# Attention scores from split operands that are made one pair ahead, and a fused band addition and maximum

## What was changed

Scores are made by three products of fp32r operands: rounded queries by rounded keys, the rest of the queries by rounded keys, rounded queries by the rest of the keys. ScalarE makes the rounded parts of the next pair and VectorE the rests, one piece after each of several units, into buffers for two pairs (for all four pairs in the latent attention, `wide`). The hardware loop over pairs becomes four unrolled copies. Where there is a band, one VectorE instruction adds it, negates the sum, stores it and keeps the minimum, which is the negated maximum; the exponential then reads the stored value with a scale of -1.

```diff
@@ -758,19 +758,24 @@
                     sp.wait_ge(loaded.sem, loaded.done(len(pairs) - 1))
             loaded.advance(len(pairs))
-        def attention(pairs, rows, q_of, k_of, scale, v_of, vdim, store, band=None, k_pair=None, causal=False):
+        def attention(pairs, rows, q_of, k_of, scale, v_of, vdim, store, band=None, k_pair=None, causal=False, wide=None):
             U, AHEAD = 8, 2
             with ExitStack() as ctx:
-                high = P if k_pair else 96
                 probs, probs_t, biased = h[:, 0:4, :], h[:, 4:6, :], h[:, 6:8, :]
-                qs, ks = h_hi_f[0:high, 0:2, :], h_hi_f[0:96, 2:4, :]
+                if k_pair:
+                    more_f, more = sb_both(ctx, "more_operands", [P, 4, S])
+                    q_hi, q_lo = (lambda i: h_hi[:, i % 2 * 2:i % 2 * 2 + 2, :]), (lambda i: h_hi[:, 4 + i % 2 * 2:6 + i % 2 * 2, :])
+                    k_hi, k_lo = (lambda i: more[:, i % 2, :]), (lambda i: more[:, 2 + i % 2, :])
+                else:
+                    q_hi, k_hi, q_lo, k_lo = (lambda i, b=b: b[0:rows, 2 * i:2 * i + 2, :] for b in wide)
                 negmax, den, recip = sb(ctx, "negmax", [P, 2]), sb(ctx, "den", [P, U]), sb(ctx, "recip", [P, U])
                 sc_ps, pt_ps, o_ps = bank[0:2] + bank[6:8], bank[2:4], bank[4:6]
                 scores_left = maxed if band is not None else exped
+                parts = 3 if k_pair else 2
                 def keys(u):
@@ -778,9 +783,8 @@
                 def over_pairs(eng, body):
-                    with eng.Fori(0, pairs - 1) as i:
-                        body(i, False)
-                    body(pairs - 1, True)
+                    for i in range(pairs):
+                        body(i, i == pairs - 1)
                 def ahead(step, i, u, last):
@@ -796,8 +800,11 @@
                             if u == 0:
                                 pe.wait_ge(staged.sem, staged.done(i))
                             pe.wait_ge(scores_left.sem, scores_left.freed(i * U + u, 4))
-                            nc.tensor.matmul(sc_ps[u % 4][:, 0:keys(u)], qs[0:high if k_pair else rows, u % 2, u // 2 * P:u // 2 * P + P],
-                                             k_pair(i)[:, 0:keys(u)] if k_pair else ks[0:rows, u % 2, :], start=True, stop=True).then_inc(scored.sem, 1)
+                            m, own = u % 2, slice(u // 2 * P, u // 2 * P + P)
+                            for n, (q, k) in enumerate(((q_hi, k_hi), (q_lo, k_hi), (q_hi, k_lo))):
+                                keys_of = k(i)[:, 0:keys(u)] if k_pair else k(i)[:, m, :]
+                                last = nc.tensor.matmul(sc_ps[u % 4][:, 0:keys(u)], q(i)[:, m, own], keys_of, start=n == 0, stop=n == 2)
+                            last.then_inc(scored.sem, 1)
                         def turn(i, u):
                             pe.wait_ge(exped.sem, exped.done(i * U + u))
@@ -827,14 +834,23 @@
                     @block.vector
                     def _(dve):
-                        def stage(i):
-                            for m in range(2):
-                                own = slice(m * rows, m * rows + rows) if k_pair else slice(0, rows)
-                                last = dve.tensor_scalar(qs[own, m, :], q_of(i, m), scale, None, ALU.mult)
-                                if not k_pair:
-                                    last = dve.tensor_copy(ks[0:rows, m, :], k_of(i, m))
-                            last.then_inc(staged.sem, 1)
+                        def stage(i, part=None):
+                            for n in range(3) if part is None else (part,):
+                                if n == 2 and not k_pair:
+                                    continue
+                                dve.wait_ge(rounded.sem, rounded.done(i * parts + n))
+                                if n == 0:
+                                    src, hi = (k_pair(i), k_hi(i)) if k_pair else (k_of(i), k_hi(i))
+                                    last = dve.tensor_tensor(k_lo(i), src, hi.bitcast(F32), ALU.subtract)
+                                elif k_pair:
+                                    m = n - 1
+                                    own = slice(m * rows, m * rows + rows)
+                                    last = dve.scalar_tensor_tensor(q_lo(i)[own, m, :], q_of(i, m), scale, q_hi(i)[own, m, :].bitcast(F32), ALU.mult, ALU.subtract)
+                                else:
+                                    last = dve.scalar_tensor_tensor(q_lo(i), q_of(i), scale, q_hi(i).bitcast(F32), ALU.mult, ALU.subtract)
+                                if n == parts - 1:
+                                    last.then_inc(staged.sem, 1)
                         def peak(i, u):
                             b = u % 2
@@ -842,9 +858,8 @@
                             dve.wait_ge(exped.sem, exped.freed(i * U + u, 2))
                             if band is not None:
                                 w0 = (3 - u // 2) * P
-                                dve.tensor_tensor(biased[:, b, 0:keys(u)], sc_ps[u % 4][:, 0:keys(u)], band(i, b)[:, w0:w0 + keys(u)], ALU.add)
-                                dve.drain()
-                                dve.tensor_reduce(negmax[:, b:b + 1], biased[:, b, 0:keys(u)], AX, ALU.max, negate=True).then_inc(maxed.sem, 1)
+                                dve.tensor_tensor_reduce(biased[:, b, 0:keys(u)], sc_ps[u % 4][:, 0:keys(u)], band(i, b)[:, w0:w0 + keys(u)], -1.0, 3.0e38,
+                                                         ALU.add, ALU.min, negmax[:, b:b + 1]).then_inc(maxed.sem, 1)
                             else:
                                 dve.tensor_reduce(negmax[:, b:b + 1], sc_ps[u % 4][:], AX, ALU.max, negate=True).then_inc(maxed.sem, 1)
@@ -857,15 +872,17 @@
                         def pair(i, last):
                             for u in range(U):
                                 ahead(peak, i, u, last)
-                                if u + AHEAD == U - 1 and not last:
-                                    stage(i + 1)
+                                if 2 <= u < 5 and not last:
+                                    stage(i + 1, u - 2)
                                 if u >= 2:
                                     finish(i, u - 2)
                             finish(i, U - 2)
                             finish(i, U - 1)
                         if k_pair:
-                            dve.memset(qs[rows:P, 0, :], 0.0)
-                            dve.memset(qs[0:rows, 1, :], 0.0)
+                            for q in (q_hi, q_lo):
+                                for i in range(2):
+                                    dve.memset(q(i)[rows:P, 0, :].bitcast(F32), 0.0)
+                                    dve.memset(q(i)[0:rows, 1, :].bitcast(F32), 0.0)
                         stage(0)
                         for u in range(AHEAD):
                             peak(0, u)
@@ -878,23 +895,41 @@
                             act.wait_ge(maxed.sem, maxed.done(i * U + u))
                             act.wait_ge(pturned.sem, pturned.freed(i * U + u, 4))
                             act.activation(probs[:, u % 4, 0:keys(u)], biased[:, b, 0:keys(u)] if band is not None else sc_ps[u % 4][:], ACT.Exp,
-                                           bias=negmax[:, b:b + 1], accum_out=den[:, u:u + 1]).then_inc(exped.sem, 1)
+                                           bias=negmax[:, b:b + 1], scale=1.0 if band is None else -1.0, accum_out=den[:, u:u + 1]).then_inc(exped.sem, 1)
                         def copy(i, u):
                             act.wait_ge(pturned.sem, pturned.done(i * U + u))
                             act.wait_ge(mixed.sem, mixed.freed(i * U + u, 2))
                             act.activation(probs_t[:, u % 2, 0:keys(u)], pt_ps[u % 2][:, 0:keys(u)], ACT.Copy).then_inc(pcopied.sem, 1)
+                        def stage(i, n):
+                            if k_pair and i >= 2 and n == 0:
+                                act.wait_ge(scored.sem, scored.done((i - 1) * U - 1))
+                            if n == 0:
+                                last = act.activation(k_hi(i), k_pair(i) if k_pair else k_of(i), ACT.Copy)
+                            elif k_pair:
+                                own = slice((n - 1) * rows, n * rows)
+                                last = act.activation(q_hi(i)[own, n - 1, :], q_of(i, n - 1), ACT.Copy, scale=scale)
+                            else:
+                                last = act.activation(q_hi(i), q_of(i), ACT.Copy, scale=scale)
+                            last.then_inc(rounded.sem, 1)
                         def pair(i, last):
                             for u in range(U):
                                 copy(i, u)
                                 ahead(expo, i, u, last)
+                                if u < parts and not last:
+                                    stage(i + 1, u)
+                        for n in range(parts):
+                            stage(0, n)
```

(7 more changed lines are left out.)

## What the kernel has to compute

```python
# dilated mixture and neighbourhood attention, 8 heads of 64: a bias per (query, key), NEG_INF where masked
s = jnp.einsum('bgnqhd,bgnkhd->bgnhqk', qs, kw).astype(jnp.float32) * (hd ** -0.5) + bias
s = jnp.where(valid[None, None, :, None], s, NEG_INF)
m = jnp.max(s, -1, keepdims=True)
p = jnp.exp(s - m)
...
# latent attention (_mla), 8 heads of 96: no bias
s = jnp.einsum('bhqd,bkhd->bhqk', qblk, k).astype(jnp.float32) * scale
p = jax.nn.softmax(s, -1)
return jnp.einsum('bhqk,bkhd->bqhd', p, v.astype(jnp.float32)).astype(v.dtype)
...
```

## The kernel as it stood

| what | before |
| --- | --- |
| median of 3 runs | 3847.52 us |
| profiled execution, its own time | 3850.01 us |
| its span | 3848.2 us |
| TensorE busy | 3414.9 us (89%) |
| VectorE busy | 2077.8 us (54%) |
| ScalarE busy | 906.6 us (24%) |
| granted clock, mean | 0.945 of full speed |

### Its profile

One profiled execution on the slowest core, in us unless ns is written; L12 is line 12 of the kernel. 1 busy time (PEld: TensorE's weight loads), 2 busy tenths in 40 slices (PEclk: granted clock), 3 DMA queues, 4 the chain that ended last, 5 costly groups with the idle time before them and its releaser, 6 DMA issues. The chain is left out here.

```text
span 3848.2 us, 51274 instructions
## 1 busy us (share of the span) xinstructions
PE 3414.9 (89%) x20984; PEld 2687.6 (70%) x20984; DVE 2077.8 (54%) x2752; ACT 906.6 (24%) x1524; POOL 449.1 (12%) x341
## 2 busy tenths in 40 slices
PE   6977899999588999989978896899989669899998
PEld 4652678877466887778847785688868547578786
DVE  4362544543265444479876674423446564478744
ACT  1141510111033224022243432122020341110104
POOL 1000011100001345200014440000020000000001
PEclk8998999999889999999989998999999889999998
DMA  4201023222401454322210001132222201222222
GB/s 137 70 5 55 0 66 109 82 91 101 112 1 53 146 195 156 108 98 91 96 42 22 3 3 67 66 109 88 88 89 88 91 1 59 94 88 87 76 92 78
DMA packets 204999, 298.63 MB, mean 78 GB/s; under 512 B 26322, under 2 KB 106334, under 8 KB 204670
## 3 DMA queue, kind: packets, MB, share of 16 engines
q1 hardware_dynamic: 204798, 295.76, 23.0%
HBM read 291.42 MB, written 4.32 MB: 77 GB/s over the span
## 5 line engine op out<-in xcount | busy, mean ns | idle before, releaser
L438 PE MATMUL bank<-h_hi_cut,ring_hi_cut 128*128 128x512 f32 x1960 | 775.1, 395 | 70.7 <-DVE ring_cut L546 32.4
L438 PE MATMUL bank<-h_hi_cut,ring_cut 128*128 128x512 f32 x1960 | 768.0, 392 | 0.0
L438 PE MATMUL bank<-h_cut,ring_hi_cut 128*128 128x512 f32 x1864 | 731.5, 392 | 0.0
L487 DVE CAST ring_hi_cut<-ring 128x4096 fp32r<-128x4096 f32 (+3 forms) x89 | 188.0, 2112 | 639.9 <-DMA ring<-in_ffn_w_gu 140.4
L438 PEld LDWEIGHTS bank<-h_hi_cut,ring_hi_cut 128*128 128x128 f32 x1960 | 370.9, 189 | 154.1 <-issue 42.8
L438 PEld LDWEIGHTS bank<-h_hi_cut,ring_cut 128*128 128x128 f32 x1960 | 370.5, 189 | 80.4
L438 PEld LDWEIGHTS bank<-h_cut,ring_hi_cut 128*128 128x128 f32 x1864 | 352.9, 189 | 76.6 <-issue 2.2
L489 DVE TENSOR_TENSOR ring_cut<-ring,ring_hi_cut 128x4096 fp32r<-128x4096 f32 (+3 forms) x89 | 362.0, 4067 | 6.7
L438 PE MATMUL bank<-hidden_cut,ring_hi_cut 128*128 128x512 f32 x848 | 325.3, 396 | 0.0
L330 POOL TENSOR_TENSOR work<-work 128x512 f32<-128x512 f32 x42 | 63.0, 1500 | 1630.0 <-ACT work L314 1628.7
L438 PEld LDWEIGHTS bank<-hidden_cut,ring_hi_cut 128*128 128x128 f32 x848 | 160.0, 189 | 39.8 <-issue 1.2
(11 more groups left out here) (532 smaller groups left out, 5878.9 us busy)
## 6 DMA issues: line engine op xcount, KB each, us to landing
ring<-in_ffn_w_gu SPq DMA_DIRECT2D x44, 1024.0 KB, 7.0
ring<-in_w_in SPq DMA_DIRECT2D x21, 2048.0 KB, 7.7
ada_w<-in_ada_w SPq DMA_DIRECT2D x12, 2048.0 KB, 8.2
ring<-in_w_up SPq DMA_DIRECT2D x22, 1024.0 KB, 6.4
ring<-in_w_ff_in SPq DMA_DIRECT2D x8, 2048.0 KB, 7.8
ring<-in_w_ff_out SPq DMA_DIRECT2D x8, 2048.0 KB, 8.0
ring<-in_ffn_w_down SPq DMA_DIRECT2D x8, 1536.0 KB, 6.5
ring<-in_w_out SPq DMA_DIRECT2D x6, 2048.0 KB, 7.9
```

The lines of the kernel that those rows point to most:

```text
L438: last = nc.tensor.matmul(to, lhs, rhs, start=st and q == 0, stop=sp_ and q == len(parts) - 1)
L487: dve.tensor_copy(high, whole)
```

## Expected

TensorE was taken to set the pace in the attention stages. Score products -20 and -4, double buffer -16, VectorE relief -3 and later starts +6 summed to -37 us: 3811 us, range 3796 to 3830 us.

## Measured

The kernel now needs 0.64% less time.

The changed kernel takes 3823.55 us (median of 4 runs, 3819.35 to 3825.14) against 3847.76 us before (4 runs): 24.2 us less, a ratio of 0.9936 with a 95% interval of 0.9924 to 0.9948. The forecast was 3811 us, 37 us less.

What follows compares the result with a forecast made beforehand.

Steps and rivals of the forecast that it cites:

- lies beside TensorE: VectorE's separate reduction in the attention stages: its 60 us or so overlap TensorE's work and don't come off the time.
- the relief of VectorE: Without the separate reduction, TensorE's idle time shrinks by perhaps 1 us a stage, 3 us in the three banded stages.
- The wait at a change of pair: TensorE's 1.32 us wait for scaled queries goes with the double buffer: 12 changes x 1.3 = 16 us.
- Three fp32r products at 0.23 us each: Score product: 0.70 instead of 0.91 us per 512-key unit, saving 20 us in three stages, 4 us in the causal one.
- The later starts: Rounding, subtracting and more clearing of buffer halves before each stage's first score: 1.5 us a stage, 6 us lost.
- The way to a slower kernel: Fused instruction far longer than addition plus reduction; VectorE paces units at about 2.5 us, 3875 us; slower by over 0.2%: 0.04.

## Looking back

### Why the time came out at 3823.55 us

**The main cause is the fused VectorE instruction.** Put into the old kernel with only the pairs unrolled, it brought the time from 3843.47 to 3824.01 us, 19.5 us less, and the two together took 24.2 us off the old kernel (3848.18 us in the same runs), which is as much as the whole change did. With the addition and the maximum apart again in the changed kernel, the time was 3850.25 us, 26.7 us more and no different from before the change (ratio 1.0005, interval 0.9996 to 1.0015). The three-product scores and the second buffer shortened the stages by another 20 us, and the later starts of the stages took 16.7 us of it back.

Point by point:

1. *The forecast held that the reduction "lies beside TensorE, so its 60 us or so don't come off the time", and counted 3 us for the relief of VectorE.* This step failed, and it is the largest miss: about 20 of the 60 us did come off. TensorE showed no idle time in the steady units, but VectorE was nearly as full: in a unit of 2.19 us it stood still for about 0.4 us, and only half of that was a wait for TensorE. Work that comes only now and then (scaling the next queries, dividing two finished outputs in a row at the end of a pair) had no room there and arrived late at TensorE. Three rows of the first stage before the change (start us, duration us, engine; in brackets the idle time ahead and what ended it):

```profile
206.17 1.08 PE L813 MATMUL bank<-v_a,h 128*128 x8 [1.11 <-DVE pool L2466]
...
215.71 0.28 DVE L2466 TENSOR_SCALAR pool<-bank,recip 128x64 f32 x1 [0.19 <-issue]
...
216.18 0.69 DVE L845 TENSOR_TENSOR h<-bank,ring_hi 128x512 f32<-128x512 f32 x1 [0.19 <-PE bank L799]
```

   The first of them comes after each of the three changes of pair: TensorE waits 1.11 us for a division, besides the 1.32 us for the scaled queries. The forecast saw that late VectorE work was part of the idle time and let it shrink by 1 us a stage; with the fused instruction and the pairs unrolled, no wait for a division is left in this stage. In the causal stage the short units made it worse: VectorE was busy for 48.12 of 62.60 us, and for 33.96 of 51.20 us with the fused instruction and the pairs unrolled. That stage fell by 9.0 us with nothing but the fusion (60.2 to 51.2 us), the two other banded ones by 5.7 and 5.4 us, the latent one, which has no band, by nothing (76.3 and 76.5 us).

2. *The wait at a change of pair, 1.3 us times 12, was to go with the double buffer: 16 us.* The wait went, but most of it was not the buffer's. In the first stage it was 1.32 us, 1.03 us with the pairs unrolled alone, and 0.28 us with the fused instruction as well and still one buffer, where the scaling no longer stood behind a separate reduction in VectorE's order. In the latent stage it had been 0.93 us, not 1.3 us. The Trainium skill (TensorE: Matmul & The Clock Gate, "Architectural detail: the array is 16× 32×32, not 1× 128×128") says that ScalarE and VectorE keep strictly to the order of their queues; the traces agree, since the scaling began right after the reduction (0.60 us after its start) in the old kernel and right behind the fused instruction (0.62 us after its start) in the other. With the fused instruction there and one float32 product as the score, staging one pair ahead into the second buffer took the stages from 275.5 to 271.2 us: 4.3 us, not 16 us.

3. *Three fp32r products at 0.23 us each were to take 0.70 instead of 0.91 us: 24 us with the causal stage.* The direction was right, the size too large. The score takes 0.78 us, because the first of the three holds TensorE for 0.31 us; a unit shrank by 0.17 us, from 2.19 to 2.02 us. In the latent stage, product by product:

```profile
440.65 0.48 PE L806 MATMUL bank<-c_qkv_cut,h_hi_cut 96*128 96x512 f32 x1
440.96 0.40 PE L806 MATMUL bank<-c_qkv_cut,ring_hi_cut 96*128 96x512 f32 x1
441.20 0.39 PE L806 MATMUL bank<-ring_hi_cut,h_hi_cut 96*128 96x512 f32 x1
441.43 0.60 PE L813 MATMUL bank<-squares,h 128*128 128x128 f32 x4
```

   The steps are 0.31, 0.24 and 0.23 us; the rate in a long run of such products was read, and the first one behind a product of another kind was not. The Trainium skill (TensorE: Matmul & The Clock Gate, "Wait — 56ns, not 53.3ns?") gives 215.7 ns from start to start at 512 columns for back-to-back products at the 2.4 GHz level of the clock, by which three would take an estimated 0.65 us; the trace, at a granted clock of 1.00 in these units, is above that in each step. With a single float32 product put back in the changed kernel, the time was 3833.19 us, so the split is worth 9.6 us (16.1 us by the lengths of the stages, which is 96 units of 0.17 us), not 24 us; the causal stage gained nothing from it (50.7 us without, 50.8 us with the split).

4. *The later starts were to cost 6 us.* They cost 16.7 us by the traces. Eight clearings of 0.63 us each come ahead of the first subtraction on VectorE, six more than before, and three stages have them. They were mentioned in the forecast but not multiplied by their time, which the old trace showed for two of them. With the clearing on GpSimd the three stages began 4.19 us sooner each, 12.6 us in all, and the kernel took 3806.95 us, 16.6 us less than the changed kernel; the other 4 us lie outside the starts, in work between the stages.

5. *The way to a slower kernel, a fused instruction that runs far longer than the two it replaces,* did not come about: it takes 0.69 us and 0.08 us for reading the minimum, where addition and reduction took 0.69 us each.

6. The unrolling was not in the forecast at all, and it is worth 3.6 us (interval of the ratio 0.9979 to 0.9998; 6.8 us by the lengths of the stages).

So the total was off by 12.5 us, and the parts by more. By the lengths of the stages and their starts, the products gave 16.1 us instead of 24, the buffer 4.3 instead of 16, the fusion 19.9 instead of 3, the unrolling 6.8 instead of nothing, and the starts took 16.7 instead of 6. That the sum still came near the measured time is mostly luck: gains counted too high and a cost counted too low largely offset the gains that were counted too low or left out. What stays open is some 4 us between the stages and the gap between 9.6 and 16.1 us for the split: the same instructions between the stages differ by a few us between profiles. The mean granted clock was 0.941 to 0.943 in the runs of the changed kernel, 0.943 to 0.945 with the single float32 product and 0.945 to 0.947 before the change; that this makes the gap is not shown.

### What to carry to other kernels

That one engine is never idle in the steady part does not prove that a nearly as full second engine is free: look at what that one must do now and then, and read its idle time per unit (here 0.4 of 2.19 us) before a saving on it is counted as zero. When several changes come together, cut each one out and put each one in alone; here the one that looked harmless gave the gain, and the largest edit, split and double buffer, changed the time by no more than the noise (3824.01 to 3823.55 us), as its later starts (16.7 us) took back most of what its shorter stages gave (20.4 us); without the fused instruction it made the kernel 6.8 us slower (3843.47 to 3850.25 us). What a stage clears or prepares ahead of its first product was on the path here, once per stage; an idle engine, here GpSimd, was the better place for it.

### What was not expected

- Three products with three weight loads save only 0.13 us of the 0.91 us of one float32 product: 0.78 us for 3 x 512 columns, with 0.08 us lost at the first of them.
- The fused addition and minimum costs VectorE the same 0.69 us as the plain addition, plus a read of 0.08 us.
- In the hardware loop VectorE's store came 0.35 us after the start of the reciprocal, with an idle time put down to "issue"; in the unrolled copies of the same code it came after 0.23 us, with none. The old kernel shows both, as its last pair is written out behind the loop. The first stage's timeline, before:

```profile
215.36 0.15 DVE L853 RECIPROCAL recip<-den 128x1 f32<-128x1 f32 x1
...
215.71 0.28 DVE L2466 TENSOR_SCALAR pool<-bank,recip 128x64 f32 x1 [0.19 <-issue]
...
255.96 0.15 DVE L853 RECIPROCAL recip<-den 128x1 f32<-128x1 f32 x1
...
256.19 0.28 DVE L2466 TENSOR_SCALAR pool<-bank,recip 128x64 f32<-128x64 f32 x1
```

and unrolled:

```profile
196.44 0.15 DVE L852 RECIPROCAL recip<-den 128x1 f32<-128x1 f32 x1
...
196.67 0.28 DVE L2465 TENSOR_SCALAR pool<-bank,recip 128x64 f32<-128x64 f32 x1
```

- GpSimd cleared 64x512 elements in 0.52 us, one 0.56 us after the other, against 0.63 us apart on VectorE.
